# Attention layers with fewer keys and queries in front of the score steps

## What was changed

The head of an attention layer computes keys and values of three tiles in layer 0 and of two in layer 2, and the queries of one pair of heads for tile 0. The remaining key and value tiles are computed behind step 8; the first eight steps take no other work in between. The other fifteen query tiles are taken in six groups among the other work of the steps, whose order and weights are rearranged, and the credit per step is 3.0 for 2.72 and 2.58. VectorE writes the keys once; two DMAs per tile copy them, with the halves exchanged, to the second copy, and scores wait for the copy of their own tile. The gain of the head's keys and first query is applied by ScalarE and not by VectorE, and the head's roots alternate between two buffers. In layer 0 tile 0's keys and query come before the sum of tile 1, and the squares of the tiles have two sets of buffers. In layer 2 the norm of the layer before is finished on TensorE ahead of the steps.

```diff
 
-RATE = {0: 2.72, 2: 2.58}
...
+TABLE_TILES = (0, 1, 2, 3, 0, 1, 2, 3)
+
+QUERIES = (((0, 0), (0, 1)), ((0, 2), (0, 3)), ((1, 0), (1, 1)), ((1, 2), (1, 3)),
+           ((2, 0), (2, 1), (3, 0), (3, 1)), ((2, 2), (2, 3), (3, 2), (3, 3)))
+
+ROPES = [("k", 0), ("q", 0, 0), ("k", 1), ("k", 2), ("k", 3)] + [("q", *one) for group in QUERIES for one in group][1:]
+EARLY = {0: 3, 2: 2}
+LATE_STEP = 8
 SPAN = 30
...
                 e = li // 2
+                def queries(n):
+                    item(("q", li, n), self.d_win[e, 1 + n % 2])
+
+                def conv(half, k):
+                    item(("c", li, half, k), self.d_win[e, k])
+
                 item(("kv", li), self.d_win[e, 0])
-                for k in range(2):
-                    item(("q", li, 0, k), self.d_win[e, 1 + k])
+                queries(0)
+                queries(1)
+                conv(0, 3)
+                conv(0, 4)
+                conv(0, 5)
+                queries(2)
+                conv(0, 6)
+                conv(0, 7)
+                queries(3)
+                conv(0, 8)
+                queries(4)
+                for k in range(4):
+                    if k == 2:
+                        queries(5)
+                    item(("out", li, 0, k), self.d_wout[e, k])
+                for k in range(4):
+                    item(("out", li, 1, k), self.d_wout[e, k])
                 for k in range(3, 9):
-                    item(("c", li, 0, k), self.d_win[e, k])
-                for k in range(2):
-                    item(("q", li, 2, k), self.d_win[e, 1 + k])
-                for tt in range(2):
-                    for k in range(4):
-                        item(("out", li, tt, k), self.d_wout[e, k])
-                for k in range(3, 9):
-                    item(("c", li, 1, k), self.d_win[e, k])
+                    conv(1, k)
                 for tt in range(2, 4):
...
         for li in range(0, DEPTH, 2):
-            for use in range(0 if li else 2, len(TABLE_TILES[li])):
-                self.sp_tables(sp, li, use)
+            if li:
+                self.sp_tables(sp, li, 0)
+                self.sp_tables(sp, li, 1)
+            for tt in range(4):
+                self.sp_keys(sp, li, tt)
+                self.sp_tables(sp, li, tt + 2)
+            self.sp_tables(sp, li, 6)
+            self.sp_tables(sp, li, 7)
...
+    def sp_keys(self, sp, li, tt):
+
+        sp.wait_ge(self.dve_done, ("k", li, tt))
+        t0, t1 = tt * 512, tt * 512 + 512
+        for half in range(2):
+            p0, q0 = half * 64, 64 - half * 64
+            sp.dma(self.kT[p0:p0 + 64, S + t0:S + t1], self.kT[q0:q0 + 64, t0:t1])
+            sp.then_inc(self.k_twice[tt], ("k twice", li, tt, half), n=16)
...
-        for tt in range(4):
-            if li == 0 and tt < 3:
-                self.pe_tile_sum(pe, tt + 1)
-            self.pe_keys(pe, li, tt)
-            if li:
-                self.pe_side.until(base + (6 if tt == 0 else 19))
-            if self.in_head(li, tt):
-                self.pe_queries(pe, li, tt)
-        self.turn = 6
+        for tt in range(EARLY[li]):
+            self.pe_key(pe, li, tt, self.next_bank(pe))
+            if li and tt == 0:
+                self.pe_side.until(base)
+                self.turn = self.ring % 4 * 2
+            self.pe_value(pe, li, tt, self.next_bank(pe))
+            if tt == 0:
+                b = self.next_bank(pe)
+                for _ in self.pe_query(pe, li, 0, 0, b):
+                    pass
+            self.pe_key_sum(pe, li, tt, self.next_bank(pe))
+            if tt == 0:
+                self.pe_query_sum(pe, li, 0, 0, self.next_bank(pe))
+                if li == 0:
+                    self.pe_tile_sum(pe, 1)
+            if li == 0 and tt < 2:
+                self.pe_tile_sum(pe, tt + 2)
+        if li:
+            self.ring = (self.turn + 1) // 2
+            self.pe_side.until(base + SPAN - 1)
         fill = self.pe_fill(pe, li)
         side = Side()
         side.begin(self.pe_tile_sums(pe, li))
         credit, cost = 0.0, 0.0
         for i in range(len(STEPS) + LAG):
             pe.now = i
+            if i == LATE_STEP:
+                late = range(EARLY[li], 4)
+                for tt in late:
+                    self.acquire(pe, 6)
+                    self.pe_key(pe, li, tt, 6)
+                    self.acquire(pe, 7)
+                    self.pe_value(pe, li, tt, 7)
+                for tt in late:
+                    b = 6 + tt % 2
+                    self.acquire(pe, b)
+                    self.pe_key_sum(pe, li, tt, b)
             if i < len(STEPS):
                 self.pe_scores(pe, li, i)
-                credit = min(credit + RATE[li] - AHEAD_OF_VALUES / 16, 4)
+                if i >= LATE_STEP:
+                    credit = min(credit + RATE[li] - AHEAD_OF_VALUES / 16, 4)
             if i > LAG and (i - LAG) % 16 == 0:
                 credit += AHEAD_OF_VALUES
             while credit > 0 and cost is not None:
@@ -1252,22 +1311,23 @@
         b = self.next_bank(pe)
         for c in range(NCH):
...
         o = (qt * 4 + j) * 512
         for hh in range(2):
             p0, p1 = hh * 64, hh * 64 + 64
-            pe.mm(self.bank(b + hh), self.kT[p0:p1, g * S + kc * 128:g * S + kc * 128 + 128],
+            k0 = (g ^ hh) * S + kc * 128
+            pe.mm(self.bank(b + hh), self.kT[p0:p1, k0:k0 + 128],
                   self.qT[p0:p1, o:o + 512], True, True)
         pe.then_inc(self.pe_done, ("scores", li, i))
...
@@ -1426,14 +1478,20 @@
                 yield 1
             self.out_at[li, tt] = pe.now
 
-        first, then = self.between(li)
-        yield from queries(first)
-        yield from conv(0)
-        yield from queries(then)
-        yield from out(0)
-        yield from out(1)
-        yield from conv(1)
-        yield from out(2)
+        yield from queries(QUERIES[0][1:])
+        yield from queries(QUERIES[1])
+        yield from conv(0, 0, 2)
+        yield from queries(QUERIES[2])
+        yield from conv(0, 2, 3)
+        yield from queries(QUERIES[3])
+        yield from conv(0, 3, 4)
+        yield from queries(QUERIES[4])
+        yield from out(0, 0, 4)
+        yield from queries(QUERIES[5])
+        yield from out(0, 4, NCH)
+        yield from out(1, 0, NCH)
+        yield from conv(1, 0, 4)
+        yield from out(2, 0, NCH)
...
+            act.wait_ge(self.prm_in[0], "prm")
             self.act_tile_squares(act, 0)
             self.act_tile_root(act, 0)
-        for tt in range(4):
-            if li == 0 and tt < 3:
-                self.act_tile_squares(act, tt + 1)
-            act.wait_ge(self.pe_done, ("k", li, tt))
-            if tt:
-                act.wait_ge(self.pe_done, ("sum", ("q", li, tt - 1, 3) if self.in_head(li, tt - 1) else ("k", li, tt - 1)))
-            act.act(self.qsq[tt % 2][:, :], self.bank(self.where.get(("k", li, tt), 0)), AF.Square)
-            act.then_inc(self.act_done, ("k sq", li, tt))
-            act.wait_ge(self.pe_done, ("v", li, tt))
-            act.act(self.vT[:, tt * 512:tt * 512 + 512], self.bank(self.where.get(("v", li, tt), 0)), AF.Copy)
-            act.then_inc(self.act_done, ("v", li, tt))
+        for tt in range(EARLY[li]):
+            self.act_key(act, li, tt)
             if li and tt == 0:
-                self.act_side.until(base + 6)
-            self.act_rope_root(act, ("k", li, tt), self.num, "k sum")
-            if li == 0 and tt < 3:
-                self.act_tile_root(act, tt + 1)
+                self.act_side.until(base + 1)
+            self.act_value(act, li, tt)
             if li and tt == 1:
-                self.act_side.until(base + 19)
-            for j in range(5 if self.in_head(li, tt) else 0):
-                if j < 4:
-                    act.wait_ge(self.pe_done, ("sum", ("q", li, tt, j - 2) if j >= 2 else ("k", li, tt)))
-                    self.act_query_square(act, li, tt, j, j % 2)
-                if j:
-                    self.act_rope_root(act, ("q", li, tt, j - 1), self.num, "q sum")
+                self.act_side.until(base + 11)
+            self.act_rope_root(act, ("k", li, tt), "k sum")
+            if tt == 0:
+                self.act_query_square(act, li, 0, 0)
+                self.act_scaled(act, ("q", li, 0, 0))
+                if li == 0:
+                    self.act_tile_squares(act, 1)
+                self.act_rope_root(act, ("q", li, 0, 0), "q sum")
+                if li == 0:
+                    self.act_tile_root(act, 1)
+            if li == 0 and tt < 2:
+                self.act_tile_squares(act, tt + 2)
+                self.act_tile_root(act, tt + 2)
+        if li:
+            self.act_side.until(base + SPAN - 1)
         soft, fill, side = Side(), Side(), Side()
         soft.begin(self.act_softmax(act, li))
         fill.begin(self.act_fill(act, li))
         side.begin(self.act_tile_roots(act, li))
         for i in range(len(STEPS) + LAG):
+            if i == LATE_STEP:
```

(206 more changed lines are left out.)

38 lines of the change are left out of this document (19 added, 19 removed).

## The computation

```python
def attn_shortconv_mixer(h, w_in, q_g, k_g, conv_w, w_out, tables):
    proj = h @ w_in
    q, k, v, gate_b, gate_c, conv_in = jnp.split(proj, splits, axis=-1)
    q = apply_axial_rope(rmsnorm(q.reshape(B, S, 8, 64), q_g), tables)
    k = apply_axial_rope(rmsnorm(k.reshape(B, S, 2, 64), k_g), tables)
    attn_out = gqa_block_attention(q, k, v.reshape(B, S, 2, 64))
    conv_out = gate_b * dwconv3(gate_c * conv_in, conv_w)
    return jnp.concatenate([attn_out, conv_out], axis=-1) @ w_out
```

## The kernel as it stood

| | us |
|---|---|
| median of 3 runs | 3190.24 |
| profiled execution, its own time | 3187.23 |
| span of its slowest core (of 3170.2 to 3185.7) | 3185.7 |
| PE busy | 2949.4 (93%) |
| DVE busy | 1957.0 (61%) |
| ACT busy | 1780.9 (56%) |
| POOL busy | 968.8 (30%) |

### One profiled run, no edit

The page is one execution under the profiler, slowest core; times in us unless marked ns, Lnnn a source line. Parts: engine busy times, 40 slices in busy tenths (PEclk is TensorE's granted clock), DMA queues, the critical chain, the costliest instruction groups (busy, mean ns, idle before and its releaser), DMA issues.

```text
span 3185.7 us, 44642 instructions; the slowest of 8 cores (3170.2 to 3185.7 us)
## 1 busy us (share of the span) xinstructions
PE 2949.4 (93%) x18888; PEld 1613.1 (51%) x18888; DVE 1957.0 (61%) x2486; ACT 1780.9 (56%) x2151; POOL 968.8 (30%) x956
## 2 busy tenths in 40 slices
PE   3799999999999999999959988999999999999997
PEld 1232223666666666666622222246666666666664
DVE  4635552847778686838383447338387877868272
ACT  3678766646464554636336876766453646444342
POOL 0000310535243342525210013016252525335252
PEclk8899999999999999999979999999999999999998
DMA  6111213566646455566702121146675564656684
GB/s 158 47 27 34 47 27 62 97 116 107 109 81 113 80 100 93 100 113 105 118 25 52 27 40 27 23 84 103 110 113 94 94 112 79 114 92 122 109 139 101
DMA packets 79112, 270.26 MB, mean 85 GB/s; under 512 B 8768, under 2 KB 8896, under 8 KB 78912
## 3 DMA queue, kind: packets, MB, share of 16 engines
q0 software_dynamic: 66816, 243.30, 46.0%
q1 hardware_dynamic: 12096, 24.10, 2.5%
HBM read 502.25 MB, written 8.39 MB: 160 GB/s over the span
## 4 chain that ended last, share of the span: by engine, by line
PE 78%; ACT 8%; DVE 7%; DMA 4%; POOL 1%; issue 1%; SPq 0%; POOLq 0%; DVEq 0%; ACTq 0%
PE ps L229 78%; DMA w<-w_up 3%; ACT t L235 2%; ACT L235 2%; ACT root L235 2%; DVE xT L240 1%; DVE rope L240 1%; DVE hT L245 1%; DVE rope L251 1%; POOL act L240 1%; DMA xT<-xT 1%; ACT pt L235 1%; POOL xT L240 1%; DVE qT L240 1%; DVE oev L245 1%
## 5 line engine op out<-in xcount | busy, mean ns | idle before, releaser
L229 PE MATMUL ps<-hT,w 128*128 128x344 bf16 (+6 forms) x9664 | 1569.8, 318 | 81.4 <-DMA w<-w_up 29.4
L245 DVE SCALAR_TENSOR_TENSOR t<-ps,prm,t 128x683 f32<-128x683 f32 (+4 forms) x1056 | 973.1, 927 | 482.4 <-ACT t L235 456.2
L229 PEld LDWEIGHTS ps<-hT,w 128*128 128x128 bf16 x9664 | 914.8, 98 | 649.6 <-issue 97.7
L235 ACT ACTIVATE t<-ps,prm 128x683 f32<-128x683 f32 (+4 forms) x528 | 436.3, 827 | 516.0 <-PE ps L229 479.6
L235 ACT ACTIVATE pt<-ps,cst 128x1024 bf16<-128x1024 f32 x512 | 565.5, 1113 | 208.8 <-PE ps L229 206.7
L240 POOL TENSOR_TENSOR act<-t,t 128x683 bf16<-128x683 f32 (+4 forms) x264 | 433.4, 1642 | 669.3 <-ACT t L235 617.3
L229 PE MATMUL ps<-act,w 128*128 128x343 bf16 (+5 forms) x4224 | 632.3, 309 | 2.9 <-ACT ev L235 2.9
L229 PEld LDWEIGHTS ps<-act,w 128*128 128x128 bf16 x4224 | 411.4, 98 | 213.8 <-ACT ev L235 7.2
L235 ACT ACTIVATE ev<-ps 128x683 f32<-128x683 f32 (+4 forms) x96 | 71.1, 740 | 425.4 <-PE ps L229 425.4
L235 ACT ACTIVATE t<-t 128x683 f32<-128x683 f32 (+4 forms) x264 | 202.5, 767 | 48.6 <-DVE t L245 47.6
L229 PE MATMUL ps<-qT,kT 64*128 64x512 bf16 x1024 | 201.8, 391 | 16.4 <-DVE kT L240 14.2
(11 more groups left out here) (92 smaller groups left out, 2123.7 us busy)
## 6 DMA issues: line engine op xcount, KB each, us to landing
w<-w_up POOLq DMA_DIRECT2D x264, 512.0 KB, 5.6
w<-w_dn POOLq DMA_DIRECT2D x132, 512.0 KB, 6.2
w<-w_in POOLq DMA_DIRECT2D x34, 512.0 KB, 6.2
w<-w_out POOLq DMA_DIRECT2D x32, 512.0 KB, 6.0
xT<-xT SPq DMA_DIRECT2D x32, 256.0 KB, 11.3
cos<-cosT SPq DMA_DIRECT2D x13, 256.0 KB, 3.7
sin<-sinT SPq DMA_DIRECT2D x13, 256.0 KB, 4.7
yT<-xT SPq DMA_DIRECT2D x8, 343.5 KB, 3.5
```

The costliest lines, as they stand in the source:

```text
L229: self.put(self.e.matmul(out, lhsT, rhs, start=start, stop=stop))
L235: self.put(self.e.activation(out=out, in_=in_, func=func, scale=scale, **kw))
L245: self.put(self.e.scalar_tensor_tensor(out=out, in0=in0, scalar=scalar, in1=in1, op0=op0, op1=op1))
```

## Measured

The kernel now needs 1.3% less time.

The changed kernel takes 0.987 of the time before (95% interval 0.9823 to 0.9918): 3141.1, 3141.6 and, in the profiled execution, 3156.4 us, against 3190.

A forecast was written before the change was run, and what follows sets the result against it. The prediction took a chain across engines, not TensorE's work, to bound the kernel where the change acts. Gains of 22 us in layer 0 and 16 in layer 2 make 38, giving 3152 us, range 3125 to 3175.

The forecast's parts named there:

- First scores were forecast 35 us earlier: Layer 0, start of the steps: first scores near 78 us instead of 113.12, 35 us earlier.
- one key tile and three queries: Layer 0, TensorE work moved from head into steps: key tile 4.2 us, three queries 6.8 us.
- 2 for waits: Layer 0: 2 us of waits come back besides the moved work, leaving a gain of 22 us.
- First scores were forecast 59 us earlier: Layer 2, start of the steps: first scores near 1621 us instead of 1680.17, 59 us earlier.
- 24 of TensorE's work: Layer 2, work moved out of the head comes back: two key tiles 8.4 us, seven queries 15.9 us.
- 12 of wait for the second key tile: Layer 2: second key tile stands behind the last range's norm on VectorE, some 12 us of wait.
- 5 for steps without other work and the late key tiles: Layer 2: eight unfilled steps and the late block add 5 us.
- 2 where queries fall into stretches that ScalarE fills: Layer 2: query stretches where ScalarE already holds 19.48 of 20 us cost 2 us, gain 18 becoming 16.
- the single key write and the gain moved to ScalarE: Attention heads: three of four VectorE products per key tile and the gain products leave VectorE; no separate size.
- mere moved work: Both layers: TensorE's work is only moved; a late key tile comes back at 4.2 us in layer 0.
- The head's wait of tile 0's keys for tile 1's squares: Layer 0's head: this wait is removed; the sum at 35.38 us came after 13.54 us idle.
- The strongest way to the slow side: Steps of both layers: ScalarE and VectorE can't serve fifteen queries, late ones stop in-order scores several us each; 3215 us.

## Review

### Why the prediction was right, and where its terms were not

The forecast was 3152 us (3125 to 3175), 1.2% faster, by TensorE's work being moved out of a head where it idles. The measured ratio is 0.987 (3148 us by it), and the cores' median span fell by 42.9 us where 38 were forecast. The reason holds; that the sum comes so near is in part luck, since some of its terms are off by more than the total and cancel.

**The main cause, shown.** More than half of the gain comes from taking query tiles out of the attention layers' heads: three in layer 0, seven in layer 2. With these queries put back in the head and everything else left as changed, the kernel took 0.9938 of the time before: 25 of the 43 us by which the cores' spans had shrunk were gone, 18.3 in layer 2 and 6.9 in layer 0. The converse agrees: with the queries out, but all keys in the head and written by VectorE alone, the gain on VectorE and the old order in layer 0 (tile 1's sum ahead of tile 0's keys), the kernel took 0.9864, and its median span was 3134.6 us against 3135.2 of the changed kernel. (Both kernels keep the credit, the order of the other work, the doubled buffers and the place of the norm in layer 2 as changed.)

In a head a query costs its time on VectorE, in series, for which TensorE waits. In before's head a query tile came every 4.28 us, the time from one VectorE gain product to the next; its TensorE work is 2.27 us. Timeline of VectorE in the kernel before, layer 2 (start, us, instructions):

```profile
1622.02 0.75 DVE L251 TENSOR_SCALAR rope<-ps,prm 128x512 f32<-128x512 f32 x1
...
1625.51 0.68 DVE L240 TENSOR_TENSOR qT<-rope,num 128x512 bf16<-128x512 f32 x1
1626.30 0.75 DVE L251 TENSOR_SCALAR rope<-ps,prm 128x512 f32<-128x512 f32 x1
```

In the steps the same chain runs beside scores and values. The difference, 2.0 us a query (1.9 in the kernel with the queries put back, where a turn took 4.14), is near the 2.3 and 2.6 us that each query cost when put back.

**Layer 0: the net right by luck.** First scores were forecast 35 us earlier and came 46.5 earlier on the traced core. Of these, 35.0 are idle time of TensorE that left the head (69.5 to 34.6 us) and 11.6 work that moved into the steps. Forecast to come back were 13 us: one key tile and three queries, 11, and 2 for waits. The stretch of steps grew by 23.8: 11.9 of work, as forecast, and 11.9 of idle time (12.8 to 24.7). So the net, forecast 22, is 22.7 there and 25.0 as the cores' median, with both terms some 11 us short. The mis-sized term of what comes back is the 2 us for waits. TensorE's waits in the steps for exponentials rose from 0.9 to 8.6 us and for the softmax's denominators from 0 to 3.9. Of these 12.5, 5.2 lie in the first steps (2.18 and 3.04) and 4.50 at the layer's end: the other work has run out some steps early, and TensorE waits for the last exponentials. This wait stands at the end of both attention layers in the changed kernel, on all cores in layer 0, and not in before.

```profile
502.76 0.61 PE L229 MATMUL ps<-convT,w 128*128 128x512 bf16 x2
...
510.60 0.64 PE L229 MATMUL ps<-pt,vT 128*64 128x512 bf16 x2 [4.50 <-ACT pt L235]
```

**Layer 2: more gain than forecast.** First scores were forecast 59 us earlier, and 43 to come back: 24 of TensorE's work, 12 of wait for the second key tile, which on VectorE stands behind the last part of the norm of the layer before, 5 for steps without other work and the late key tiles, 2 where queries fall into stretches that ScalarE fills; gain 16. On the traced core first scores came 60.6 us earlier, and 38.9 came back: 22.9 of work and 16.0 of idle time where 19 were forecast. The gain is 21.7 (20.6 as the median). The wait behind the norm was there, at 9.36 us; a second wait of 5.86, for a late key tile, stands where 5 were put. Missing from the forecast are two things that work against each other: the waits for exponentials and denominators in the steps rose from 1.1 to 11.8 us, and waits for VectorE's results (attention outputs, their numerators, the convolution) fell from 18.2 to 2.6. Which part of the change removed the latter was not tested; the order of the other work and the credit may have.

**What the argument credited too much.** It named the single key write and the gain moved to ScalarE among what the change removes. With VectorE writing the copy in place of the transfer, the layers ended 2.9 and 0.3 us later: some 3 us. The gain was not put back alone; where ScalarE applied it to the head's queries, VectorE waited 0.76 us for it, and a query's turn went only from 4.28 to 4.14 us. The argument charged the late keys as mere moved work; in layer 2 they are worse than that. With all keys in the head layer 2 was 7.5 us shorter and layer 0 5.6 us longer, and the cores' median span was 3130.2 us, 5.0 less than that of the changed kernel. The head's wait of tile 0's keys for tile 1's squares, on the other hand, was worth what it seemed: put back alone, it cost layer 0 8.8 us, more than the three queries there.

**The parts do not add.** With the queries out, the late keys, the transfer, the gain on ScalarE and the order together gain nothing that can be measured (+9.1 us in layer 0, -10.0 in layer 2 when they are undone). Undone one at a time, the late keys, the transfer and the order cost layer 0 5.6, 2.9 and 8.8 us, 17.3 in all. With the queries in the head, everything else that was changed still gains 18 us (3178.1 to 3160.1 by the median spans). The strongest way to the slow side, fifteen late queries stopping the scores, did not come: in the steps TensorE waited 1.2 us per layer for a query's square, and no scores waited for a query.

Open: how much of these 18 us the credit, the order of the other work, the doubled buffers for roots and squares and the place of layer 2's norm carry, since they stayed in every variant; and whether the transfer pays in the total.

### What to carry to other kernels

Price what stands in front of a dense stage by the engine that paces it there, not by its TensorE time: ten queries cost about 25 us in the heads beyond their TensorE work, which the steps absorb. An earlier first instruction is not a gain in itself; follow it to the end of the stage, since scores that start 46 us earlier ended layer 0 23 to 25 us earlier, and in layer 2 a later start (all keys first) ended 7.5 us sooner. When a change has several parts that all shorten one idle stretch, undo each alone and also keep the largest alone, for their gains overlap.

### What the runs showed of the hardware

A transfer of 64 KB from one half of the partitions to the other took 1.9 us at the least from issue to landing, 2.1 in the median and 9.7 at the most (sixteen of them, issued by SyncE). The Trainium skill, DMA: Bandwidth & Descriptors, section "Anatomy of one DMA — SWDGE (gpsimd) path", gives for transfers on GpSimd's path a fixed cost near 2.0 us each, whatever their size; the median here is near it, on another path. Against it, in the kernel where VectorE writes the copy, its products for the keys took 0.69 us in the median, and a half of 64 partitions costs as much as a whole of 128 (six products, four halves and two wholes, all took 0.68 to 0.69 us).

A wait inside the steps can cost TensorE's clock besides its own length. In layer 2 a sum took 0.39 us at 1623.97 us; the pair of scores behind the 5.86 us without work that followed took 0.61, and the pair at 1633.15 us 0.39 again. Around the longer wait the clock was low already: the products just ahead of the 9.36 us without work took 0.64 us, and the four pairs of scores behind it 0.61 each. The granted clock over 1590 to 1610 us is 0.59, between TensorE's two levels of 1.2 and 2.4 GHz and near the lower, and 0.76 in the 20 us after. Rows and windows of core 7:

```profile
1599.50 0.64 PE L229 MATMUL ps<-pt,vT 128*64 128x512 bf16 x2
...
1623.97 0.39 PE L229 MATMUL ps<-qsq,blk 128*128 128x512 bf16 x1 [0.47 <-ACT vT L235]
...
1633.15 0.39 PE L229 MATMUL ps<-qT,kT 64*128 64x512 bf16 x2
```

```profile
1590.00:1610.00 20.00, 7.98 (x31) 2.30 (x30) 10.25 (x15) 9.27 (x12) 0.00 (x0) 0.59 0.10 32
1610.00:1630.00 20.00, 13.89 (x106) 6.38 (x106) 6.71 (x12) 10.42 (x14) 0.57 (x1) 0.76 0.31 72
```
